# Attention steps of a hybrid decoder layer: weighted values moved ahead of the transposes on TensorE, and their sum ahead of the difference on VectorE

### Which function is being tuned?

```python
def block(args):
    q_blk, i = args                      # 128 queries
    q_pos = i * Q_BLOCK + jnp.arange(Q_BLOCK)
    sc = jnp.einsum('bhcqd,bhckd->bhcqk', q_blk, kt).astype(jnp.float32)
    causal = k_pos[None, :] <= q_pos[:, None]
    sc = jnp.where(causal, sc, -jnp.inf)
    p = jax.nn.softmax(sc, axis=-1)
    p_diff = p[:, :, 0] - lam * p[:, :, 1]
    return jnp.einsum('bhqk,bhkv->bhqv', p_diff.astype(vt.dtype), vt)

o = lax.map(block, (qb, jnp.arange(nb)))
o = rms_norm(o, subln_g) * (1.0 - lambda_init)
```

### What was edited?

On TensorE a step now runs: scores of block i, weighted values of block i - 2, transposes of block i - 1, the whole quarter of the projection, transposes of block i - 4. Before, the weighted values came behind the projection, and in step 0 two of the projection's four column blocks were taken ahead of the transposes. On ScalarE the copy of the weighted values' low part is now the first thing of a step, ahead of the copies of the transposes and of the exponentials. On VectorE the sum of the two parts is now ahead of the difference.

```diff
--- before.py
+++ after.py
@@ -1091,6 +1091,8 @@
 
             def step_of(par, i, lag=0, first=False, last=False):
 
+                if lag < 3 and not (first and i < 2):
+                    take_u_lo((i - 2) % TT)
                 if lag < 2 and not (first and i < 1):
 
                     wait_for(act, pv_done, t.at(-2))
@@ -1116,8 +1118,6 @@
                             raw_gates(i // 4, i // 2 % 2)
                         else:
                             proj_hi_of(1 - par, i // 4, i // 2 % 2)
-                if lag < 3 and not (first and i < 2):
-                    take_u_lo((i - 2) % TT)
                 if not (first and i < 4):
                     y_hi(par if i >= 4 else 1 - par, (i - 4) % TT)
                 if lag < 3 and not (first and i < 2):
@@ -1672,6 +1672,8 @@
                     for b in range(before // 4 + 1):
                         blocks = min(4, before + 1 - 4 * b)
                         transposed_lo(b, lambda s: pt[:, before % 2, s, 4 * b:4 * b + blocks, :], blocks)
+                if lag < 3 and not (first and i < 2):
+                    sum_u((i - 2) % TT)
                 if not lag:
                     freed_first = i == TT - 1 and not last
                     difference(i, (lambda: proj_lo_of(1 - par, 1, 1)) if freed_first else None)
@@ -1686,8 +1688,6 @@
                         split_next()
                     if i % 2 == 1 and not last and not freed_first:
                         proj_lo_of(1 - par, i // 4, i // 2 % 2)
-                if lag < 3 and not (first and i < 2):
-                    sum_u((i - 2) % TT)
                 if not (first and i < 4):
                     y_lo(par if i >= 4 else 1 - par, (i - 4) % TT)
                 t.next()
@@ -2429,23 +2429,16 @@
                     if i == 4:
                         pe.wait_ge(proj_lo, p.at(-2))
                     scores(par, i)
-
-                ahead = 2 if not lag and i == 0 and not first else 0
-                if ahead:
-                    proj_part(0, 0, 1 - par, piece=(0, ahead))
-                newer = (0, 0)
+                if lag < 3 and not (first and i < 2):
+                    weighted_values(par if i >= 2 else 1 - par, (i - 2) % TT, (0, not (first and i < 5)))
                 if lag < 2 and not (first and i < 1):
-                    before = (i - 1) % TT
-                    diff_transposed(before)
-                    newer = (1, before // 4)
+                    diff_transposed((i - 1) % TT)
                 if lag == 1:
 
                     pe.wait_ge(exp_done, 2 * HEADS * TT)
                     half_job(xn, 0)
                 if not lag:
-                    proj_part(i // 4, i % 4, 1 - par, piece=(ahead, 4))
-                if lag < 3 and not (first and i < 2):
-                    weighted_values(par if i >= 2 else 1 - par, (i - 2) % TT, newer)
+                    proj_part(i // 4, i % 4, 1 - par)
                 if lag < 5 and not (first and i < 4):
                     y_transposed((i - 4) % TT)
                 t.next()
```

### What does the profiler show before the change?

How to read it: one execution, slowest core, us unless ns; L and a number is a source line. 1 busy time by engine, 2 the same in 40 slices (tenths; PEclk the granted TensorE clock), 3 DMA queues, 4 the chain that set the end, 5 groups by cost and what they waited for, 6 DMA issues and landing times. The chain is left out here.

```text
span 1790.8 us, 25006 instructions
## 1 busy us (share of the span) xinstructions
PE 1757.9 (98%) x8496; PEld 1455.6 (81%) x8496; DVE 1144.8 (64%) x1848; ACT 735.7 (41%) x1477; POOL 251.2 (14%) x558
## 2 busy tenths in 40 slices
PE   6999999999999999999999999999999999999997
PEld 5887888888878888888888888888888888888885
DVE  4318989899875764441365655776665655657775
ACT  4216666666743333342222123343333333344553
POOL 3221222222110001112100102101010000100011
PEclk9999999999999999999999999999999999999998
DMA  7431222222132223326735712223323323673443
GB/s 243 138 95 48 72 72 71 71 71 70 51 139 83 81 66 106 118 88 225 262 106 165 258 60 94 95 94 113 116 104 104 114 88 105 230 269 100 142 141 118
DMA packets 139111, 214.20 MB, mean 120 GB/s; under 512 B 7616, under 2 KB 95168, under 8 KB 138000
## 3 DMA queue, kind: packets, MB, share of 16 engines
q1 hardware_dynamic: 110240, 109.06, 19.5%
q0 software_dynamic: 28784, 104.04, 16.0%
HBM read 150.69 MB, written 62.39 MB: 119 GB/s over the span
## 5 line engine op out<-in xcount | busy, mean ns | idle before, releaser
L2679 PE MATMUL ps<-d_op 128*128 128x512 f32 x924 | 210.4, 389 | 0.1
L2679 PEld LDWEIGHTS ps<-d_op 128*128 128x128 f32 x924 | 173.3, 188 | 36.8 <-DVE d_op L1540 0.5
L2623 PE MATMUL ps<-s_op,t_op_T 128*128 128x512 f32 x720 | 169.9, 389 | 0.0
L2376 PE MATMUL ps<-xn,ring 128*128 128x512 f32 x672 | 167.0, 398 | 0.0
L2623 PEld LDWEIGHTS ps<-s_op,t_op_T 128*128 128x128 f32 x720 | 135.2, 188 | 28.0
L2376 PEld LDWEIGHTS ps<-xn,ring 128*128 128x128 f32 x672 | 122.5, 188 | 24.1
L2489 PE MATMUL ps<-s_op,x_op_T 128*128 128x512 f32 x540 | 127.4, 389 | 0.0
L2489 PEld LDWEIGHTS ps<-s_op,x_op_T 128*128 128x128 f32 x540 | 101.4, 188 | 21.0
L2623 PE MATMUL ps<-hn,t_op_B 128*128 128x512 f32 x480 | 115.1, 389 | 0.0
L2623 PEld LDWEIGHTS ps<-hn,t_op_B 128*128 128x128 f32 x480 | 90.1, 188 | 18.7
L1062 ACT ACTIVATE e_t<-ps,neg_max 128x256 f32<-128x256 f32 (+7 forms) x128 | 94.1, 741 | 15.4 <-DVE neg_max L1643 13.9
(11 more groups left out here) (263 smaller groups left out, 3383.4 us busy)
## 6 DMA issues: line engine op xcount, KB each, us to landing
pair<-in_w_gate_up_dram SPq DMA_DIRECT2D x20, 1024.0 KB, 5.2
rf_pieces<-s_scratch SPq DMA_DIRECT2D x74, 256.0 KB, 2.6
x_pair<-in_w_in_dram SPq DMA_DIRECT2D x15, 1024.0 KB, 6.2
raw<-in_w_in_dram SPq DMA_DIRECT2D x28, 512.0 KB, 4.1
s_scratch<-gated_ff POOLq DMA_DIRECT2D x40, 256.0 KB, 2.4
gate_in<-gate_scratch POOLq DMA_DIRECT2D x18, 512.0 KB, 3.6
v_scratch<-v_out POOLq DMA_DIRECT2D x32, 256.0 KB, 2.6
vh<-v_scratch POOLq DMA_DIRECT2D x16, 512.0 KB, 5.3
```

What stands on the lines that cost most here:

```text
L2376: last = pe.matmul(ps[:, proj_bank(first, half), :], proj_weights(which, par, a)[:, P * k:P * (k + 1)], xn[:, b, k, HALF * half:HALF * (ha ...
L2623: last = pe.matmul(ps[:, bank, :], t_op[name][:, a, k, :], block(b, k), start=opens and (k, a, b) == (0, HH, HH), stop=(k, a, b) == (3, LL ...
L2679: last = pe.matmul(ps[:, DOWN_BANKS[product][i], :], d_op[:, g % 4, a, P * i:P * (i + 1)], d_op[:, g % 4, 2 + b, :], start=opens and (a, b ...
```

### What were the times without the change?

| what | value |
|---|---|
| time, median of 3 runs | 1791.98 us (1791.95 to 1792.02) |
| profiled execution, its own time | 1792.47 us |
| its span | 1790.8 us |
| PE busy | 1757.9 us (98%) |
| PEld busy (weight loads, overlap PE) | 1455.6 us (81%) |
| DVE busy | 1144.8 us (64%) |
| ACT busy | 735.7 us (41%) |
| POOL busy | 251.2 us (14%) |
| TensorE's granted clock over the span | 0.996 |

### Faster or slower?

The kernel needs nearly the same time, 0.37% more.

| | before | after |
|---|---|---|
| time, median | 1791.98 us (1791.87 to 1792.02, 5 runs) | 1798.91 us (1797.72 to 1799.86, 5 runs) |
| profiled execution, its own time | 1792.47 us | 1798.16 us |
| its span | 1790.8 us | 1796.5 us |

The ratio is 1.0037, with a 95% interval of 1.0025 to 1.0048: the change made the kernel slower by 0.37%, about 7 us.

The account below looks back on a forecast made before the run. The prediction took TensorE to set the pace, so only waits count: 0.75 us for each of seven turns, 5.2 us, less the 1.0 us wait, 1791.98 + 4.2 = 1796.2 us. It predicted 1796.0 us, range 1791.0 to 1801.0.

Parts of the forecast that it names:

- TensorE sets the pace: Attention, 300 to 350 us: TensorE is busy 50.00 of 50.00 us, so a reordering can only remove or add waits.
- the next head's scores would wait 0.35 us: Turn between heads: two exponentials end near 307.8 us, the next head's scores are wanted at 307.45, so wait about 0.35 us.
- the transposes of the next step would wait another 0.4 us: After the turn: the difference ends near 310.3 us, its transposes are wanted near 309.9, another 0.4 us of waiting.
- narrower blocks keep some slack: Steps away from a head's widest block: some slack stays, so no cost was counted there.
- a turn costs 0.75 us: Each of seven turns from head to head: 0.75 us, 5.2 us in all.
- VectorE being later behind the second block: Behind a head's second block: VectorE a little later, as copies wait for eight blocks of weighted values; no size given.
- u's early copy and sum cost VectorE nothing: Every step: taking u's low part and summing it earlier costs VectorE nothing new.
- the wait of 1.0 us behind the last head would go: Attention stretch: TensorE's one wait for a difference, 1.0 us, falls away because the weighted values fill that time.
- The strongest way to the other side: Turns: copies stay off the path, no turn waits, removed waits at the stretch's ends leave the kernel at 1790.5 us.

### Why was the prediction right, and what it missed?

The main cause of the slowdown is TensorE's order: with the weighted values ahead of the transposes, ScalarE's copies of the transposes and the exponentials queued behind them come later, and where a head's widest block meets the next head's first, TensorE waits for them, 0.2 us ahead of the scores and 0.36 us ahead of the next transposes. With the new order in these two steps (a head's last, 7, and its first, 0) and the old one in all others, a head took 45.05 instead of 44.28 us and the kernel 1795.69 us, against 1792.63 us for before in runs beside it; the whole change took 45.48 us a head and 1798.91 us in all. The reverse is weaker: with the old order put back in these two steps alone the two waits went, but a head still took 45.20 us, because what steps 2 to 6 cost stayed, 0.5 us a head, and where the two orders meet new delays arose, 0.15 us in step 1 beyond the whole change and 0.17 us in step 7 beyond before.

- That TensorE sets the pace and a reordering removes no matmul, so that waits alone decide: right in the main. The matmuls are the same 8496, and 317 instead of 322 of them start in the 50 us from 300 to 350. But a third of the cost is not a wait for another engine, see the fourth point.
- That the next head's scores would wait 0.35 us for the exponentials at the turn: right in kind, too large. They start 0.41 to 0.44 us behind the row's transpose there and 0.20 us elsewhere, a wait of 0.2 us.
- That the transposes of the next step would wait another 0.4 us for the difference: right, 0.36 us.
- That narrower blocks keep some slack, so that a turn costs 0.75 us and nothing else costs anything: here the sum was too small. The two waits at the turn measured about 0.6 us together, and a whole head lost 1.20 us. Two terms were missing. Step 2's projection waits 0.2 us a head for k's low part, because with the weighted values gone from behind it the projection ends the step and its bank is emptied late; with steps 7, 0 and 1 in the old order this wait was gone and step 2 took 4.20 instead of 4.44 us. And the weighted values take 0.10 us longer behind scores than behind a projection, of which about half comes back elsewhere in the step: 0.04 to 0.07 us in each of steps 1 to 7, 0.4 us a head. With steps 2 to 6 put back in the old order, steps 3, 5 and 6 took what they had before, so this cost belongs to the order; that it comes from the weight loads behind the scores' 64-row ones is read from the traces, no run isolated it. The prediction spoke of VectorE being later behind the second block, but for another reason (copies waiting for eight blocks), and gave it no price.
- That u's early copy and sum cost VectorE nothing: borne out at the turn, where VectorE stands idle for 0.87 us between the early sum and the work that leads to the difference. More than that, the early sum is needed: with ScalarE's copy and VectorE's sum back at their old places and TensorE's order kept, the kernel took 1850.41 us, since the one bank of the weighted values is then freed too late, by 2.27 us in step 0.
- That the wait of 1.0 us behind the last head would go: right, and a second one of 0.8 us with it; 1.7 us came back there in all.
- The strongest way to the other side, that the copies do not end up on the path because ScalarE has 17 us of 50 free, did not come about: the free time lies before the transposes are there, not behind them.

The sum by what was measured is seven heads with 1.06 us on average, 7.4 us (the first has only 0.24 us), 0.7 us in the last head's steps 0 to 6, and 1.7 us back behind it: 6.4 us, where the prediction had 4.2 us. The medians differ by 6.9 us. That the kernel came within 3 us of the forecast says little of the sum: the forecast slowdown was 4.2 us and the measured one 6.9 us, and the two missing terms, 0.6 us a head, are as large as the two waits that were counted. Part of what is left lies outside the change: the profiled executions differ by 1.0 us before attention and by 1.6 us in the granted clock behind it.

The Trainium skill, "TensorE: Matmul & The Clock Gate", section "Step-by-step: what each phase is for", says that weight loads are pulled ahead of running matmuls when their row groups don't conflict or they go to the background buffer. The traces agree behind a projection, where the load runs 0.23 us ahead of its matmul, and show none of it behind the scores' 64-row loads, where the first load starts with its matmul.

### What carries over to other kernels?

On an engine that is full, moving a product ahead of another one moves all consumers of the second back by the length of the first; check the chain copy, exponential, next write of the bank at the step where both are widest, and there count how much is spare. A product between two uses of one bank is cover for the copies of that bank: before taking it away, see what else stands between them. And judge a reordering by the distance between starts per step, since busy time stayed at 99% here while each head grew by 2.7%.

### What did the runs show that was not expected?

- Three moves that look separate are one: TensorE's order without the two moves on ScalarE and VectorE cost 58 us (1850.41 us), with them 7 us (1798.91 us).
- Undoing a change in some steps doesn't give back those steps' share: with steps 2 to 6 in the old order a head took 45.56 us, no less than the 45.48 us of the whole change; and with steps 7, 0 and 1 in the old order it took 44.73 us, with step 6 put back as well 44.87 us. In total time these last two kernels are alike (1795.36 and 1795.28 us).
- After the same idle of 2.5 us, TensorE's granted clock in the following 10 us was 0.83 in one execution and 1.00 in another, worth about 1.6 us; what decides it no run here shows.
